# Normalising the softmax of a banded attention ahead of its transposes, by row sums kept by the exponentials

**Profile.** One profiled execution on the slowest core, in us unless ns is written; L12 is line 12 of the kernel. 1 busy time (PEld: TensorE's weight loads), 2 busy tenths in 40 slices (PEclk: granted clock), 3 DMA queues, 4 the chain that ended last, 5 costly groups with the idle time before them and its releaser, 6 DMA issues.

```text
span 2751.5 us, 52066 instructions; the slowest of 8 cores (2737.0 to 2751.5 us)
## 1 busy us (share of the span) xinstructions
PE 2674.6 (97%) x18220; PEld 1697.0 (62%) x18220; DVE 1712.2 (62%) x3590; ACT 966.9 (35%) x2069; POOL 790.7 (29%) x923
## 2 busy tenths in 40 slices
PE   6999999999999999999999999999999999999995
PEld 3655665666666666666565566566666666666663
DVE  0375457667667756765725754766775676667556
ACT  1565046440133033103646740654303311330236
POOL 2121055105201600340733011720250044005226
PEclk9999999999999999999999999999999999999997
DMA  9612813544543443353383256343454435434433
GB/s 153 122 32 47 212 34 67 104 86 72 91 77 63 88 82 66 67 91 71 62 231 57 45 138 131 62 75 66 80 94 76 74 63 97 74 60 81 83 61 129
DMA packets 79756, 238.13 MB, mean 87 GB/s; under 512 B 9308, under 2 KB 23908, under 8 KB 78948
## 3 DMA queue, kind: packets, MB, share of 16 engines
q0 software_dynamic: 61136, 190.24, 39.7%
q1 hardware_dynamic: 18356, 44.47, 4.8%
HBM read 406.04 MB, written 21.30 MB: 155 GB/s over the span
## 4 chain that ended last, share of the span: by engine, by line
PE 91%; issue 2%; DVE 2%; ACT 2%; POOL 1%; DMA 1%; DVEq 0%; POOLq 0%; ACTq 0%
PE ps L907 57%; PE ps L1005 12%; PE ps L964 8%; PE ps L943 4%; PE ps L952 4%; PE ps L922 1%; PE ps L1041 1%; DMA X<-xg 1%; PE ps L1022 1%; PE ps L887 1%; PE ps L1066 1%; ACT X L1251 0%; PE ps L1072 0%; POOL H L1750 0%; PE ps L1118 0%
## 5 line engine op out<-in xcount | busy, mean ns | idle before, releaser
L907 PE MATMUL ps<-X,slab 128*128 128x386 bf16 (+3 forms) x10752 | 1648.5, 314 | 5.7 <-DVE scr L1546 2.7
L907 PEld LDWEIGHTS ps<-X,slab 128*128 128x128 bf16 x10752 | 1035.3, 97 | 601.3 <-issue 27.4
L1189 ACT ACTIVATE scr<-ps,fcw_s 128x384 f32<-128x384 f32 (+1 forms) x528 | 291.2, 553 | 930.0 <-PE ps L907 929.5
L1543 DVE SCALAR_TENSOR_TENSOR scr<-ps,fcw_s,scr 128x384 f32<-128x384 f32 (+1 forms) x528 | 307.7, 583 | 302.7 <-ACT scr L1189 300.3
L1546 DVE SCALAR_TENSOR_TENSOR scr<-ps,fcw_s,scr 128x384 f32<-128x384 f32 (+1 forms) x528 | 309.1, 585 | 55.6 <-DVE scr L1543 0.9
L1512 DVE TENSOR_TENSOR xT<-xT,ps 128x768 f32<-128x768 f32 x288 | 267.7, 951 | 68.0 <-PE ps L1005 59.1
L964 PE MATMUL ps<-H,slab 128*128 128x296 bf16 (+1 forms) x1920 | 273.1, 299 | 0.0
L1672 POOL DMA_DIRECT2D slab<-w_up x88 | 47.9, 544 | 725.2 <-PE ps L907 676.4
L964 PEld LDWEIGHTS ps<-H,slab 128*128 128x128 bf16 x1920 | 185.9, 98 | 78.8 <-issue 4.2
L1553 DVE TENSOR_TENSOR H<-scr 128x384 bf16<-128x384 f32 (+1 forms) x264 | 160.7, 609 | 92.0 <-ACT scr L1207 63.6
L1224 ACT ACTIVATE scr<-xT 128x384 bf16<-128x384 f32 (+1 forms) x192 | 93.9, 495 | 211.1 <-DVE xT L1430 85.5
(11 more groups left out here) (208 smaller groups left out, 2383.2 us busy)
## 6 DMA issues: line engine op xcount, KB each, us to landing
slab<-w_up POOLq DMA_DIRECT2D x176, 512.0 KB, 7.0
slab<-w_dn POOLq DMA_DIRECT2D x96, 384.0 KB, 5.8
slab<-w_in POOLq DMA_DIRECT2D x56, 512.0 KB, 9.5
slab<-w_o POOLq DMA_DIRECT2D x32, 512.0 KB, 8.4
xT<-xr SPq DMA_DIRECT2D x16, 532.0 KB, 14.2
xT<-spill SPq DMA_DIRECT2D x16, 532.0 KB, 14.1
slab<-w_dl POOLq DMA_DIRECT2D x16, 512.0 KB, 6.9
spill<-xT SPq DMA_DIRECT2D x2, 3072.0 KB, 19.9
```

Of the source, the lines that this page charges most:

```text
L907: mm = e.matmul(PSB[s.bank][:, 0:n], lhsT=core.weights(s.slab, k, s.mcol * 128, 128), rhs=core.X(k, s.lo, s.hi), start=(k == 0), stop=(k = ...
L1189: e.activation(out=M.scr[s.buf][:, 0:m], in_=PSB[s.bank][:, 0:m], func=AF.Copy, scale=core.fcw(l, PR0[s.b] + s.j + s.t * NPAIR, 0)).then_i ...
L1543: e.scalar_tensor_tensor(out=cvt[:, 0:m], in0=ps[:, 1:1 + m], scalar=core.fcw(l, tix, 1), in1=cvt[:, 0:m], op0=ALU.mult, op1=ALU.add).then ...
```

**Starting point.**

| what | value |
|---|---|
| times of three runs | 2750.68, 3121.32, 3213.0 us (median 3121.32) |
| the profiled execution | 2753.02 us; span of its slowest core 2751.5 us |
| spans of the 8 cores in it | 2737.0 to 2751.5 us, granted clock 0.990 to 0.993 |
| TensorE busy | 2674.6 us, 97% |
| VectorE busy | 1712.2 us, 62% |
| ScalarE busy | 966.9 us, 35% |
| GpSimd busy | 790.7 us, 29% |
| chain of work that ended last | TensorE 91%, issue 2%, VectorE 2%, ScalarE 2% |

**Computes.**

```python
def _sink_attend(q, k, v, dist, valid, bias_by_dist, sinks):
    s = einsum(q, k) * ATTN_SCALE
    s = where(valid, s + bias, NEG_INF)
    m = maximum(max(s, -1), sink)
    p = exp(s - m)
    p = (p / (sum(p, -1) + exp(sink - m))).astype(v.dtype)
    return einsum(p, v)

def _layer(x, ...):
    z = x @ w_in                         # q, k, v, gates of a short convolution, pooling input
    a = attention(q, k, v)               # queries in blocks of 128, each against 256 keys
    c = gb * conv3(gc * h)
    pm = pooled means @ pool_w * pool_scale
    x = LN(ALPHA * x + concat(a, c, pm) @ w_o)
    f = (silu(g) * val) @ w_down         # g, val = conv3(x @ w_up)
    return LN(ALPHA * x + f)
```

**Change tried.** The exponential writes float32 back over the scores and accumulates each row's sum. VectorE takes the reciprocals, four heads at a time. The multiplication by the reciprocal makes the bf16 matrix that TensorE transposes: GpSimd does it for the first four heads of a unit, ScalarE for the other four. The products with ones, the exp(-ln) and the multiplication behind the product with V are gone; VectorE copies that product out of PSUM. The scaling of the second four heads of a unit stands in the plan at the head of the next unit, ahead of its first scores.

```diff
         for u in range(nu + 2):
             if u < nu:
-                if u == 0 or units[u - 1][0] != gp:
-                    step("sink", l=l, u=u, t=gp)
+                if u:
+                    step("recip", l=l, u=u - 1, j=1, arg=units[u - 1])
                 scores(u, 0)
+            elif u == nu:
+                step("recip", l=l, u=u - 1, j=1, arg=units[u - 1])
+            if u <= nu:
                 yield
             if 1 <= u <= nu:
                 transp(u - 1, 0)
             if u >= 2:
                 pv(u - 2)
             yield
             if u < nu:
+                step("recip", l=l, u=u, j=0, arg=units[u])
                 scores(u, 1)
...
 # TensorE, transposes
-                    w.wait_ge(K.aatt, ("e", l, s.u, i))
+                    w.wait_ge(*((K.gatt if i < 4 else K.aatt), ("p", l, s.u, i)))
 # TensorE, product with V
                     mm = e.matmul(PSB[7][ab * 64:ab * 64 + 64, 0:4 * nq], lhsT=vt[...], rhs=rhs, ...)
-                    mm = e.matmul(PSB[3][ab * 64:ab * 64 + 64, 0:4 * nq], lhsT=O.onerow[0:kk, 0:64], rhs=rhs,
-                                  start=(ch == 0), stop=(ch == 1))
-            mm.then_inc(*K.att.did(("den", l, s.u)))
 # ScalarE, scores
-                e.activation(out=O.P[0:nq, s.u % 2, i, 0:nk], in_=O.S[0:nq, i, 0:nk], func=AF.Exp, scale=-1.0,
-                             bias=M.small[0:nq, 8 * (s.u % 2) + i:8 * (s.u % 2) + i + 1]).then_inc(...)
+                e.activation(out=O.S[0:nq, i, 0:nk], in_=O.S[0:nq, i, 0:nk], func=AF.Exp, scale=-1.0,
+                             bias=M.small[0:nq, c:c + 1], accum_out=M.small[0:nq, 16 + c:17 + c]).then_inc(...)
+        elif s.kind == "recip" and s.j == 1:
+            for i in range(4, 8):
+                w.wait_ge(K.vatt, ("r", l, s.u, 1))
+                e.activation(out=O.P[0:nq, s.u % 2, i, 0:128 + nq], in_=O.S[0:nq, i, 0:128 + nq], func=AF.Copy,
+                             scale=M.small[0:nq, 16 + c:17 + c]).then_inc(*K.aatt.did(("p", l, s.u, i)))
 # ScalarE, pv
-            e.activation(out=rden, in_=PSB[3][:, 0:4 * nq], func=AF.Ln).then_inc(...)
-            e.activation(out=rden, in_=rden, func=AF.Exp, scale=-1.0).then_inc(...)
 # VectorE
+        elif s.kind == "recip":
+            w.wait_ge(K.aatt, ("e", l, s.u, 4 * s.j + 3))
+            e.reciprocal(out=den, in_=den).then_inc(*K.vatt.did(("r", l, s.u, s.j)))
         elif s.kind == "scores":
+            if s.u:
+                w.wait_ge(*((K.aatt if s.j else K.gatt), ("p", l, s.u - 1, 4 * s.j + 3)))
+            e.tensor_copy(out=O.S[:, 4 * s.j:4 * s.j + 4, 0], in_=M.nsk[...])
...
-                        w.wait_ge(K.aatt, ("e", l, s.u - 1, i))
+                        w.wait_ge(*((K.gatt if i < 4 else K.aatt), ("p", l, s.u - 1, i)))
 # VectorE, pv_out
-            e.tensor_tensor(out=M.H[...], in0=PSB[7][...], in1=M.rden[...], op=ALU.mult).then_inc(...)
+            e.tensor_copy(out=M.H[...], in_=PSB[7][...]).then_inc(...)
 # GpSimd
+        elif s.kind == "recip" and s.j == 0:
+            for i in range(4):
+                w.wait_ge(K.vatt, ("r", l, s.u, 0))
+                if s.u > 1:
+                    w.wait_ge(K.att, ("t", l, s.u - 2, 1))
+                e.tensor_scalar(out=O.P[0:nq, s.u % 2, i, 0:128 + nq], in0=O.S[0:nq, i, 0:128 + nq],
+                                scalar1=M.small[0:nq, 16 + c:17 + c], scalar2=None, op0=ALU.mult).then_inc(*K.gatt.did(("p", l, s.u, i)))
```

More of the change, by code:

```diff
@@ L108, in __getattr__ @@
         return lambda *a, **k: self
-ONES = "tile att sums aev aatt aln vev vatt vln gwin gv0 gln gws".split()
+ONES = "tile att sums aev aatt aln vev vatt vln gwin gv0 gln gws gatt".split()
 SIXTEENS = ("ident sk skd prat dtab kcT veff vrow pw cw psc stc stp lnp fcw stf spill oconv opool oks offno").split()
@@ L312, in pv @@
         def pv(u):
-            step("pv", l=l, u=u, arg=units[u], free=(bank_free.get(7), bank_free.get(3)))
+            step("pv", l=l, u=u, arg=units[u], free=bank_free.get(7))
             bank_free[7] = (K.vatt, ("o", l, u))
-            bank_free[3] = (K.aatt, ("ln", l, u))
         def pv_out(u):
@@ L1063, in tensor_program @@
                         rhs = O.PT[0:kk, s.u % 2, ab, ch, :, 0:nq]
-                    if ab == 0 and ch == 0 and s.free[0] is not None:
-                        w.wait_ge(*s.free[0])
+                    if ab == 0 and ch == 0 and s.free is not None:
+                        w.wait_ge(*s.free)
                     mm = e.matmul(PSB[7][ab * 64:ab * 64 + 64, 0:4 * nq], lhsT=vt[0:kk, b, kv * 64:kv * 64 + 64], rhs=rhs,
                                   start=(ch == 0), stop=(ch == 1))
[L1068 to L1071, removed]
-                    mm = e.matmul(PSB[3][ab * 64:ab * 64 + 64, 0:4 * nq], lhsT=O.onerow[0:kk, 0:64], rhs=rhs,
-                                  start=(ch == 0), stop=(ch == 1))
-            mm.then_inc(*K.att.did(("den", l, s.u)))
+            mm.then_inc(*K.att.did(("pv", l, s.u)))
         elif s.kind == "d1":
@@ L1257, in scalar_program @@
                 w.wait_ge(K.vatt, ("s", l, s.u, i))
-                e.activation(out=O.P[0:nq, s.u % 2, i, 0:nk], in_=O.S[0:nq, i, 0:nk], func=AF.Exp, scale=-1.0,
-                             bias=M.small[0:nq, 8 * (s.u % 2) + i:8 * (s.u % 2) + i + 1]).then_inc(*K.aatt.did(("e", l, s.u, i)))
+                c = 8 * (s.u % 2) + i
+                e.activation(out=O.S[0:nq, i, 0:nk], in_=O.S[0:nq, i, 0:nk], func=AF.Exp, scale=-1.0,
+                             bias=M.small[0:nq, c:c + 1], accum_out=M.small[0:nq, 16 + c:17 + c]).then_inc(*K.aatt.did(("e", l, s.u, i)))
+        elif s.kind == "recip" and s.j == 1:
+            gp, q0, nq = s.arg
+            for i in range(4, 8):
+                c = 8 * (s.u % 2) + i
+                w.wait_ge(K.vatt, ("r", l, s.u, 1))
+                e.activation(out=O.P[0:nq, s.u % 2, i, 0:128 + nq], in_=O.S[0:nq, i, 0:128 + nq], func=AF.Copy,
+                             scale=M.small[0:nq, 16 + c:17 + c]).then_inc(*K.aatt.did(("p", l, s.u, i)))
         elif s.kind == "transp":
@@ L1271, in scalar_program @@
                                  func=AF.Copy).then_inc(*K.aatt.did(("cp", l, s.u, 1)))
[L1272 to L1280, removed]
         elif s.kind == "d2":
@@ L1589, in vector_program @@
             last.then_inc(*K.vev.did(("sffn", l, b)))
[L1590 to L1595, removed]
+        elif s.kind == "recip":
+            den = M.small[0:s.arg[2], 16 + 8 * (s.u % 2) + 4 * s.j:20 + 8 * (s.u % 2) + 4 * s.j]
+            w.wait_ge(K.aatt, ("e", l, s.u, 4 * s.j + 3))
+            e.reciprocal(out=den, in_=den).then_inc(*K.vatt.did(("r", l, s.u, s.j)))
         elif s.kind == "scores":
@@ L1599, in vector_program @@
             w.wait_ge(K.g[gp], l)
+            w.wait_ge(K.vatt, "nsk")
+            if s.u:
+                w.wait_ge(*((K.aatt if s.j else K.gatt), ("p", l, s.u - 1, 4 * s.j + 3)))
+            e.tensor_copy(out=O.S[:, 4 * s.j:4 * s.j + 4, 0], in_=M.nsk[:, l, gp * 8 + 4 * s.j:gp * 8 + 4 * s.j + 4])
             for jj in range(2):
@@ L1626, in vector_program @@
             w.wait_ge(K.att, ("pv", l, s.u))
[L1627 to L1630, removed]
+            e.tensor_copy(out=M.H[:, 4 * gp:4 * gp + 4, q0 - BASE:q0 - BASE + nq],
+                          in_=PSB[7][:, 0:4 * nq].rearrange("p (j q) -> p j q", j=4)).then_inc(*K.vatt.did(("o", l, s.u)))
         elif s.kind == "d1":
@@ L1767, in gpsimd_program @@
                                 op=ALU.add).then_inc(*K.gws.did(("W3", l, b, i)))
+        elif s.kind == "recip" and s.j == 0:
+            gp, q0, nq = s.arg
+            for i in range(4):
+                c = 8 * (s.u % 2) + i
+                w.wait_ge(K.vatt, ("r", l, s.u, 0))
+                if s.u > 1:
+                    w.wait_ge(K.att, ("t", l, s.u - 2, 1))
+                e.tensor_scalar(out=O.P[0:nq, s.u % 2, i, 0:128 + nq], in0=O.S[0:nq, i, 0:128 + nq], scalar1=M.small[0:nq, 16 + c:17 + c],
+                                scalar2=None, op0=ALU.mult).then_inc(*K.gatt.did(("p", l, s.u, i)))
         elif s.kind == "mulg":
```

**Estimate beforehand.** TensorE was taken to bound the kernel: 29.8 us gained from the products with ones less 30 us lost to bubbles meant no change from 2750.7 us. Predicted 2750 us, range 2720 to 2795.

**Outcome.** Change in run time: +2.1%.

The changed kernel takes 2810.8 us (median; 2807.3 to 2811.1 in five runs) against 2752 us: the ratio is 1.021, with a 95% interval of 1.0197 to 1.0224. It is slower by 59 us, and the interval of the ratio lies on both sides of 2%.

A forecast was written before the change was run, and what follows sets the result against it.

The forecast's parts named there:

- 29.8 us gained: Attention on TensorE: removing the products with ones saves 14.9 us a layer, 29.8 us for both layers.
- 30 us lost: TensorE bubbles from ScalarE's fuller queue and tighter order: 10 to 20 us a layer, 15 likely, 30 us in all.
- all of it lay on the path: Claim that the products with ones are pure TensorE time, all 29.8 us on the path and the whole ideal gain.
- ScalarE's load: First layer's attention: ScalarE's busy time goes from 118.26 us to between 133 (reads hidden) and 160 us.
- the reads of the accumulator: Each of 144 exponentials a layer ends in a 186 ns read on ScalarE, at most 27 us.
- 10 to 20 us a layer: Loss from bubbles landing on TensorE in attention, 15 us a layer taken as likely.
- 80 to 95% of a shortened stretch: ScalarE's expected busy share of the first layer's attention, which would shrink from 183 to 168 us.
- Where the wait sits: First transposes of a unit need its last ScalarE copies, which come about one dense tile ahead, after exponentials and a reciprocal.
- The 5.0 us: TensorE's wait for ScalarE before a unit's first transposes in the kernel before, read as the place of the new wait.
- The strongest way to the slower side: Serial ScalarE-VectorE loop plus late GpSimd scalings in attention, ending at 2809 us; slower by over 2% had chance 0.10.
- one serial loop: Reads, reciprocals and copies between ScalarE and VectorE make 203 us, 20 us over the stretch's 183, 40 us in both layers.
- GpSimd's late scalings: GpSimd's scalings in attention come late by 0.5 us a unit, adding 18 us on top of the loop.

**Why the prediction was wrong.**

The main cause of the slowdown is ScalarE's 144 scalings. With only GpSimd's scalings left out the changed kernel still took 2808 us, with only ScalarE's left out 2764 us, and with all scalings left out 2749 us. ScalarE's scalings stand in its queue ahead of the next exponentials, the copies of the transposes and the evictions of dense tiles, so everything behind them is late, and TensorE idles and loses its clock. The forecast was no change, 2750 us with a range up to 2795, as 29.8 us gained less 30 us lost; measured were 2810.8 us. Against the kernel that lacks only the products with ones, the gain was 16 us and the loss 75: the forecast had the gain 14 us too large and the loss 45 us too small.

- **The gain of 29.8 us was about twice what it is.** The prediction took the busy time of the products with ones, 14.9 us a layer, as what they add. But they overlap with the products with V: the eight products of a unit (the plan's step of up to 128 queries for 8 heads) take 1.07 us together, and four take 0.63. With the products with ones, exp(-ln) and the multiplication alone left out, the kernel took 2736 us, 16 us less. The Trainium skill, "TensorE: Matmul & The Clock Gate", section "Part 3: Packing small matmuls — row/col tiling", says that matmuls on different tiles of the array run at the same time; the trace agrees, with 13 to 14 ns between the starts of such a pair.
- **That all of it lay on the path was right.** Without those products, and with nothing added, the 16 us that they are worth came off the time, and TensorE's idle time stayed at 76 us.
- **ScalarE's load was forecast well, and priced too low: this is the step that failed.** The prediction had ScalarE's busy time go from 118.26 us to 133 to 160 us in the first layer's attention, 15 to 42 us more, and the lower end holds: between 92 and 306 us it went from 122.3 to 139.3 us, 17 us more, with the reads of the accumulator in good part hidden (about 0.08 us of queue each, not 186 ns). For what this does to TensorE it took 10 to 20 us a layer, 30 us in all, a price that came from no row. ScalarE's scalings alone cost 60 us, from 2749 to 2808. Their own time is 40 us of it: with the same instructions, but without the handoff (ScalarE's wait for VectorE's reciprocal), the kernel took 2789 us. The handoff is the other 20. ScalarE was not full at that, as it had supposed (80 to 95% of a shortened stretch), but busy for 65% of a lengthened one.
- **Where the wait sits was half right.** The prediction named the first transposes of a unit, which need the last ScalarE scalings one tile earlier, and TensorE's waits for them are in the trace, 13.2 us in the first layer. The 5.0 us that it read as the same wait in the kernel before were for another thing, ScalarE's copy of earlier transposes out of PSUM. And with the transposes two sub-steps later in the plan the kernel still took 2802 us: TensorE then waited 11.0 us in the first layer for that copy, which stands behind the scalings in ScalarE's queue, and 8.9 us for VectorE's scores. More slack for the one use gave back only 9 us.
- **No term for the clock.** TensorE's busy time is 26 us longer than the same products take in the kernel that lacks only the ones, for the most part since TensorE falls to 1.2 GHz behind its stalls: a dense tile behind such stalls took 5.00 us and one at the full clock 2.77. From that kernel to the changed one, the span grows by 75.6 us, 49.4 of it idling and 26.2 slower products. Each microsecond of added stall so cost about half a microsecond more, which the prediction put at nothing.
- **The strongest way to the slower side came out at nearly the measured time, 2809 us, by luck.** It made reads, reciprocals and scalings one serial loop between ScalarE and VectorE, for 40 us, and put GpSimd's late scalings on top, for 18 us. The loop exists: the handoff of the reciprocal costs 20 us. But it was built on reads that are not hidden (160 us of ScalarE in the first layer, where 139.3 were measured), GpSimd's scalings add 2 us on top of ScalarE's and 16 us where they are alone, and its 0.8 us and 0.5 us a unit were read from no row. A chance of 0.10 for a slowdown of over 2% was low all the same, with a measured ratio of 1.021.

The account of the 59 us: products with ones and their reciprocals away, -16; row sums, reciprocals and sink copies, +13; ScalarE's scalings +60 (work 40, handoff 20); GpSimd's on top of those, +2. The sum is 59. Counted in the other order the scalings are GpSimd's 16 and ScalarE's 46.

What stays open is how the 13 us divide, and why a microsecond of ScalarE's work costs two thirds of one: the trace shows TensorE waiting for scalings, the scalings for the reciprocal, and in one place the reciprocal behind VectorE's wait for an eviction by ScalarE, but no run removed these links one by one.

**What to carry to other kernels.**

Before an engine with idle time is given more work, ask who stands behind it in its queue: where it passes work back and forth with another engine inside the time of a few tiles, most of its extra time can be paid. Here it was two thirds of it, and all with the handoff, at a busy share of 65%. Price a group of products by how much later the next group starts, not by its busy time, when two groups alternate. And add the clock to the stalls of TensorE: 49 us of added stalls here cost 26 us more in slower products, most of it at 1.2 GHz. The rate is not fixed: with only GpSimd scaling, 23 us of added stalls cost 7.

**What the hardware showed that I had not expected.**

- A copy with a scale by ScalarE adds 217 ns of busy time for 8 columns and 417 ns for 256: about half of its cost does not depend on the size.
- Exponentials that also sum their rows start 0.49 us apart instead of 0.41, though the trace shows a read of 188 ns behind each.
- GpSimd takes 0.90 us for a 128x256 multiplication by one value per row, from float32 to bf16; ScalarE adds 0.42 us of busy time for the same.
- Two products on different halves of the array's columns start 13 to 14 ns apart, and a pair of them with 512 columns moves the next pair back by 0.22 us. That is about the time of one: 16 dense products with 384 columns take 2.77 us, 0.17 us each, which makes 0.23 us for 512 columns (an estimate).
